# Six of eight quads by seven products, and a third buffer for weight sums, in the MLP of a two-layer decoder trunk

### Which function is being tuned?

```python
D_MODEL = 2048
SEQ = 256
D_FF = 4 * D_MODEL

def squared_relu_mlp(h, w_up, w_down):
    a = jnp.square(jax.nn.relu(h @ w_up))
    return a @ w_down

    for layer in range(DEPTH):
        ...
        h = rmsnorm(x, ln_mlp_g[layer])
        x = x + squared_relu_mlp(h, mlp_w_up[layer], mlp_w_down[layer])
```

### What was edited?

A sixth quad takes the seven-product form (the plain ones are now 2 and 5, not 2, 4 and 6), so a block has 76 pieces, not 74. A third buffer for weight sums lies where the joining later keeps its partial sums (`c_sum`), and the sums of the third such quad are made at step 39, in front of the first quad; those of the others are made at new steps. The token sums of the sixth quad are made at steps 33 and 35 and kept in `sd_nat`, which lies over the buffer `s_buf`.

```diff
-FAST_QUADS = 0, 1, 3, 5, 7
-PLAIN_QUADS = 2, 4, 6
+FAST_QUADS = 0, 1, 3, 4, 6, 7
+PLAIN_QUADS = 2, 5
+SUMS_IN = 0, 1, 2, 0, 1, 0
...
+        with nc.sbuf_tensor("sd_nat", [P, 4, 2, P], F32R) as sd_nat:
+            pass
         nat = sb("nat", [P, 2, TT, N])
...
         t_sum = [mix[:, 4096:6144].rearrange("p (i n) -> p i n", i=4),
-                 heads_flat[:, 0:2048].rearrange("p (i n) -> p i n", i=4)]
+                 heads_flat[:, 0:2048].rearrange("p (i n) -> p i n", i=4),
+                 mix[:, 6144:8192].rearrange("p (i n) -> p i n", i=4)]
...
         def sd_of(i):
-            return sd[:, i] if i < 4 else sd_last[:]
+            return sd[:, i] if i < 4 else (sd_last, sd_nat)[i - 4][:]
...
                 for j in range(32, BLOCK_PIECES):
                     if base + j + AHEAD < P_END:
                         split_hi(base + j + AHEAD)
+                    if j == 34:
+                        token_sums_hi(no, 5)
...
             def weight_sums(layer, b0, m):
...
-                t = t_sum[m % 2]
+                t = t_sum[SUMS_IN[m]]
+                if m == 2 and b0:
+                    dve.wait_ge(x_added, (ADDED_MLP0, ADDED_MLP1)[layer] + 4 * (b0 - 1) + 3)
...
-                sums = {35: 0, 37: 1, quad_at(2) - 3: 2, quad_at(4) - 3: 3, quad_at(6) - 3: 4}
+                sums = {34: 0, 36: 1, 39: 2, quad_at(3) - 1: 3, quad_at(5) - 2: 4, quad_at(6) - 1: 5}
...
                         split_lo(base + j + AHEAD)
                     if j == 33:
                         token_sums_lo(no, 4)
+                        token_sums(no, 5)
+                    if j == 35:
+                        token_sums_lo(no, 5)
                     if j in sums:
                         weight_sums(layer, b0, sums[j])
```

More of the change, by code:

```diff
@@ L147, in all_pieces @@
             for i, (kind, load, half) in enumerate(block_plan(layer, b0)):
-                count = 15 * block_no(layer, b0) + 3 * load + (1 if kind == "t13" else 3) if kind[0] == "t" else 0
+                count = 18 * block_no(layer, b0) + 3 * load + (1 if kind == "t13" else 3) if kind[0] == "t" else 0
                 put(block_base(layer, b0) + i, kind, load, half, count)
@@ L496, in raw_piece @@
                 pair = 0 if kind == "t13" else 2
-                return t_sum[load % 2][:, pair:pair + 2].rearrange("p i n -> p (i n)")
+                return t_sum[SUMS_IN[load]][:, pair:pair + 2].rearrange("p i n -> p (i n)")
             piece = raw[:, load % SLOTS, half * size:(half + 1) * size]
@@ L954, in token_sums_hi @@
             def token_sums_hi(no, i):
-                act.wait_ge(a_step, 20 * no + 4 * i + 4)
+                act.wait_ge(a_step, 24 * no + 4 * i + 4)
                 nc.scalar.copy(sd_of(i)[:, :, 0], a_sum).then_inc(sd_hi, 1)
@@ L1316, in weight_sums @@
                 one, two = pair_loads(layer, b0, q // 2)
-                done = 15 * block_no(layer, b0) + 3 * m
+                done = 18 * block_no(layer, b0) + 3 * m
                 for load in (one, two):
@@ L1331, in token_sums @@
             def token_sums(no, i):
-                done = 20 * no + 4 * i
+                done = 24 * no + 4 * i
                 if done:
@@ L1345, in token_sums_lo @@
             def token_sums_lo(no, i):
-                dve.wait_ge(sd_hi, 5 * no + i + 1)
+                dve.wait_ge(sd_hi, 6 * no + i + 1)
                 v.tensor_tensor(sd_of(i)[:, :, 1], a_sum, sd_of(i)[:, :, 0].bitcast(F32), ALU.subtract)                 .then_inc(sd_ready, 1)
@@ L1839, in mlp_block @@
                             if q in FAST_QUADS:
-                                pe.wait_ge(sd_ready, 5 * no + FAST_QUADS.index(q) + 1)
+                                pe.wait_ge(sd_ready, 6 * no + FAST_QUADS.index(q) + 1)
                                 fast_quad(base + quad_at(q), q, added0 + 1)
```

### What does the profiler show before the change?

One profiled execution on the slowest core, in us unless ns is written; L12 is line 12 of the kernel. 1 busy time (PEld: TensorE's weight loads), 2 busy tenths in 40 slices (PEclk: granted clock), 3 DMA queues, 4 the chain that ended last, 5 costly groups with the idle time before them and its releaser, 6 DMA issues.

```text
span 2071.9 us, 25827 instructions
## 1 busy us (share of the span) xinstructions
PE 2060.6 (99%) x10360; PEld 1747.0 (84%) x10360; DVE 1453.8 (70%) x1904; ACT 1087.3 (52%) x1554; POOL 80.3 (4%) x120
## 2 busy tenths in 40 slices
PE   8999999999999999999999999999999999999999
PEld 7888888888888888888888898888888888888887
DVE  6545555567966876886797688557886696697787
ACT  6546565454544544554456676444554454454454
POOL 0000000000000000000000255000000000000000
PEclk9999999999999999999999999999999999999999
DMA  8544554555565565565555433465565665656554
GB/s 283 175 155 163 163 164 161 183 183 195 194 195 195 184 215 183 183 223 183 191 195 179 155 126 123 163 188 179 181 225 182 203 203 185 201 183 207 181 183 163
DMA packets 198479, 381.96 MB, mean 184 GB/s; under 512 B 10892, under 2 KB 17112, under 8 KB 198360
## 3 DMA queue, kind: packets, MB, share of 16 engines
q1 hardware_dynamic: 198312, 380.29, 56.4%
q10 hardware_dynamic: 48, 0.02, 0.0%
HBM read 378.19 MB, written 2.10 MB: 184 GB/s over the span
## 4 chain that ended last, share of the span: by engine, by line
PE 99%; POOL 0%; ACT 0%; DVE 0%; DMA 0%; issue 0%; SPq 0%; DVEq 0%; ACTq 0%
PE psum L1547 23%; PE psum L1478 14%; PE psum L1480 14%; PE psum L1479 14%; PE psum L1550 11%; PE psum L1778 5%; PE psum L1777 5%; PE psum L1776 5%; PE psum L1621 1%; PE psum L1704 1%; PE psum L1565 1%; PE psum L1681 0%; PE psum L1520 0%; PE psum L1665 0%; PE psum L1666 0%; PE psum L1705 0%
## 5 line engine op out<-in xcount | busy, mean ns | idle before, releaser
L1009 DVE TENSOR_TENSOR halves<-raw,halves 128x1024 fp32r<-128x1024 f32 (+1 forms) x724 | 854.7, 1189 | 456.4 <-ACT halves L707 451.3
L707 ACT CAST halves<-raw 128x1024 fp32r<-128x1024 f32 (+1 forms) x724 | 730.0, 1019 | 644.0 <-PE psum L1480 341.9
L1547 PE MATMUL psum<-h,halves 128*128 128x512 f32 x2048 | 639.0, 395 | 0.0
L1550 PEld LDWEIGHTS psum<-h,halves 128*128 128x128 f32 x2048 | 380.1, 188 | 87.7
L1550 PE MATMUL psum<-h,halves 128*128 128x256 f32 x2048 | 398.0, 278 | 0.0
L1478 PE MATMUL psum<-halves,a 128*128 128x512 f32 x828 | 325.5, 393 | 0.0
L1480 PE MATMUL psum<-halves,a 128*128 128x512 f32 x828 | 322.6, 390 | 0.0
L1479 PE MATMUL psum<-halves,a 128*128 128x512 f32 x828 | 322.3, 389 | 0.0
L1547 PEld LDWEIGHTS psum<-h,halves 128*128 128x128 f32 x2048 | 314.3, 189 | 2.8
L1478 PE MATMUL psum<-halves,h 128*128 128x512 f32 (+1 forms) x508 | 201.4, 397 | 0.0
L1480 PE MATMUL psum<-halves,h 128*128 128x512 f32 (+1 forms) x508 | 194.9, 384 | 0.0
(11 more groups left out here) (251 smaller groups left out, 1861.5 us busy)
## 6 DMA issues: line engine op xcount, KB each, us to landing
raw<-in_mlp_w_up SPq DMA_DIRECT2D x128, 1024.0 KB, 5.3
raw<-in_mlp_w_down SPq DMA_DIRECT2D x128, 1024.0 KB, 5.2
raw<-in_sf_w_in SPq DMA_DIRECT2D x45, 1024.0 KB, 5.0
raw<-in_sf_w_o SPq DMA_DIRECT2D x16, 1024.0 KB, 5.1
raw<-in_mla_w_o SPq DMA_DIRECT2D x16, 1024.0 KB, 5.1
raw<-in_mla_w_down SPq DMA_DIRECT2D x8, 1024.0 KB, 5.1
raw<-in_mla_w_ukv SPq DMA_DIRECT2D x8, 1024.0 KB, 5.5
raw<-in_mla_w_uq SPq DMA_DIRECT2D x8, 768.0 KB, 4.6
```

The source lines that it names most:

```text
L707: nc.scalar.copy(half_piece(n, 0), raw_piece(n)).then_inc(hi_done, 1)
L1009: v.tensor_tensor(half_piece(n, 1), raw_piece(n), half_piece(n, 0).bitcast(F32), ALU.subtract)\
L1547: last = mm(bank, half_piece(n, 0)[:, cols], src[:, k].rearrange("p s t -> p (s t)"), start=(k == 0), stop=(k == KT - 1))
L1550: last = mm(bank[:, T:2 * T], half_piece(n, 1)[:, cols], src[:, k, 0], start=False, stop=False)
```

### What were the times without the change?

| | before |
|---|---|
| time, median of 3 runs | 2073.39 us (2072.93 to 2074.01) |
| the profiled execution's own time | 2073.62 us |
| its span in the trace | 2071.9 us |
| TensorE matmuls (PE), busy | 2060.6 us, 99% |
| VectorE (DVE), busy | 1453.8 us, 70% |
| ScalarE (ACT), busy | 1087.3 us, 52% |
| chain that ended last | PE 99% |
| granted TensorE clock | nine or more tenths in all 40 slices |
| DMA, mean rate | 184 GB/s |

### What happened to the run time?

Change in run time: +1.9%.

The kernel after takes 2112.91 us (median of 4 runs, 2112.36 to 2113.96). Against runs of the kernel before made beside it (2073.70 us) the ratio is 1.0189, with a 95% interval from 1.0177 to 1.0201: it is slower by 39.2 us. Its profiled execution took 2112.65 us, with a span of 2110.9 us.

What follows compares the result with a forecast made beforehand. TensorE was taken to bound the kernel (99% of the chain that ended last). Late piece 44, two later sets and saved matmuls gave 3.6 + 1.6 - 0.7 = 4.5 us a block, 36 us in eight: 2109 us, between 2092 and 2122.

Steps and rivals of the forecast that it cites:

- Three matmuls less a block give 5.4 us: TensorE in the quads: the sixth seven-product quad removes three matmuls, saving 0.68 us a block, 5.4 us in eight.
- VectorE has 0.6 us to spare ahead of quad 1: VectorE ahead of quad 1: 4.2 us of added work against a 0.6 us margin makes piece 44 about 3.6 us late.
- This loss falls ahead of piece 44: Quad 1's first piece: its low split comes late, by about 3.6 us in every block.
- About 0.8 us is lost at each of two more sets of weight sums, at steps 49 and 59: VectorE behind a seven-product quad's last split: split, sums and next split take some 5.5 us against a quad of 4.76.
- Eight blocks at 4.5 us: Sum over the quads: 3.6 + 1.6 - 0.7 = 4.5 us lost a block, 36 us in eight.
- The rival, that VectorE has slack which was overlooked: VectorE's added work finds slack, TensorE never waits, only the matmuls count: 2068 us; faster by over 0.2% had 0.06.

### Why was the prediction right, and what it left out?

The forecast was slower, at 2109 us within 2092 to 2122; the time is 2112.91. The main cause of the loss is that the change puts VectorE work ahead of what TensorE takes next (three low splits and one addition in a block), at places where VectorE has less time to spare than that work takes: TensorE loses 5.4 us that way in a block (its set of eight quads takes 44.65 us, not 39.89, though 0.67 us of matmuls are saved), eight times over. With the weight sums of three quads and the new token sums left out, all of these waits were gone and the kernel took 2068.21 us, 5.6 us under the kernel before.

- *Three matmuls less a block give 5.4 us.* Right. With the added sums left out, each set of quads took 39.22 us against 39.89.
- *VectorE has 0.6 us to spare ahead of quad 1, so 4.2 us of added work make its first piece, number 44, 3.6 us late.* Right in size: 3.2 us of waits and about 0.15 of slow matmuls behind them. Moving the third set of weight sums alone to a later step, with all the work kept, brought the time from 2112.91 to 2094.79 us; making such a set at the same place in the kernel before, for nothing, cost 15.5 us (1.9 us a block, against 2.6 us of work less the 0.6 us margin). The strongest evidence in the trace of the kernel after is one pair of rows: ScalarE's half of that piece was done at 524.78 us and VectorE began its own at 528.92.
- *This loss falls ahead of piece 44.* Only in part. A third of it, 1.03 us, shows two pieces earlier, where TensorE waits for VectorE to add output chunk 0 to `x_tok`. This part stayed at 1.06 us when the third set of weight sums was moved, and was gone where the token sums were left out too. It is put down to the token sums by elimination: of the added work, they alone (with their low split) stand ahead of that addition; no run left out them alone. The prediction followed only the splits and not that addition, which stands in the same queue. The total is the same: TensorE starts on piece 44 at 530.28 us, when its split is done, and what it waited before that it needn't wait there.
- *About 0.8 us is lost at each of two more sets of weight sums, at steps 49 and 59.* Right for the first (0.65 us and 0.08 behind it), too low for the second (1.08 and 0.08): another set stands three steps ahead of that one, and in the trace VectorE is busy, but for some 0.1 us, from that set's start, at 552.69 us, to the late split's end, at 562. With the two sets of steps 49 and 59 left out, both waits were gone; the time was still 2106.23 us, as TensorE's clock took back part of the gain (by estimate 6.4 us in the profiled execution, at 2103.03 us).
- *Eight blocks at 4.5 us.* Measured about 4.76 in seven, and 6.3 in one, where the clock fell to half behind the wait at quad 1. The clock was not in the sum at all. That the sum came so near is in part luck: piece 44 was put 0.25 us too late and the two later sets 0.3 us too low, which nearly cancel.
- *The rival, that VectorE has slack which was overlooked.* It has: over the span it is 71% busy, and it idles 1 us at a time later in the same quads of the kernel before (the row below is one of three such places). But idle time behind a late piece pays for nothing: with one more set of weight sums made in that kernel ahead of piece 44, two such waits were still there, and the 15.5 us were lost.

```profile
540.14 2.58 DVE L1009 TENSOR_TENSOR halves<-raw,halves 128x1024 fp32r<-128x1024 f32 x2 [1.02 <-ACT halves L707]
```

The Trainium skill says in "TensorE: Matmul & The Clock Gate", section "Architectural detail: the array is 16× 32×32, not 1× 128×128", that the queues of ScalarE and VectorE are strictly first in, first out. The trace agrees: the split of piece 44, whose input had been ready for 4.1 us, came behind three subtractions that held VectorE until 528.92 us and whose results VectorE itself first takes up at 536.90.

Not tried: an order of all six sets of weight sums that keeps the sixth quad without a wait. The runs show that the sums can be moved for a gain (18.1 us with the third set alone), and that about 5.5 us are to be had where no sum delays a split; they don't show that all the work fits.

### What carries over to other kernels?

Before work is put on an engine that is idle for 30% of the time, look at the margin of the very step it goes in front of: from the end of what that engine makes to the moment its consumer takes it. Here 2.6 us of work ahead of a margin of 0.6 us cost 1.9 us, every time round, and idle time further on gave none of it back. A saving on the engine that bounds the kernel is to be set against that loss: here 0.67 us a block against 5.4.

### What did the runs show of the hardware?

TensorE's clock fell to half behind short waits, but not each time. In the kernel after, one of the eight sets of quads shows it, in the fifth block (stretch; us; PE, PEld, DVE, ACT and POOL busy; granted clock; DMA):

```profile
1513.00:1515.00 2.00, 0.81 (x4) 0.71 (x5) 2.00 (x2) 0.16 (x1) 0.00 (x0) 1.00 0.00 0
1515.00:1519.00 4.00, 4.00 (x12) 3.15 (x11) 3.15 (x4) 1.26 (x2) 0.00 (x0) 0.57 0.88 296
1519.00:1523.00 4.00, 4.00 (x19) 3.28 (x19) 2.96 (x3) 2.84 (x3) 0.00 (x0) 1.00 0.61 232
```

```profile
1514.19 0.47 PE L1787 MATMUL psum<-halves,a 128*128 128x512 f32 x1 [2.02 <-DVE halves L1015]
...
1515.93 0.63 PE L1787 MATMUL psum<-halves,mix_r 128*128 128x512 f32 x1
1516.35 0.63 PE L1788 MATMUL psum<-halves,mix_r 128*128 128x512 f32 x1
```

TensorE had waited 0.89 and then 2.02 us within some 5 us, went on at full speed for about 1 us, and then took 0.43 us a matmul of 512 columns, the level of 1.2 GHz, until about 1518.5: 1.6 us lost. The two waits were as long in the seven sets of quads that kept their clock. The Trainium skill, in "TensorE: Matmul & The Clock Gate", section "Wait — 56ns, not 53.3ns?", has 426.7 ns from start to start for 512 columns at 1.2 GHz; the trace agrees, with 0.43 us. With the two later sets of weight sums left out (2106.23 us), four sets of quads of eight lost 1.6 us this way behind the same two waits: twice the matmuls were slow from the first one on, in the other two after about 0.5 and 1.4 us at full speed. Where the longest wait in the quads was about 1.7 us (the kernel before with one more set of weight sums) or 0.9 us (the third set moved), the granted clock stayed at 1.000. What decides whether the clock falls, and why four sets of quads fell and not one when later work was left out, is open.
